# Block products of a decoder layer: the two column halves alternate in the innermost loop

## The chip, the cores and the metric

The kernel runs on one core of a Trainium2 chip. A core has a matrix engine (TensorE, PE in the profile, with the loads of its weights shown apart as PEld), a vector engine (DVE), a scalar engine (ACT), GpSimd (POOL), a queue engine (SP) and 16 DMA engines. The metric is the device time of one execution in microseconds (us); lower is better. One fast memory (SBUF) holds the operands, and TensorE writes its sums into the eight banks of a second one (PSUM).

## The reference, cut to what matters

One layer of a hybrid decoder, for a prompt of 1024 tokens and 32 sample tokens (1056 columns in the kernel). The change is in its MLP:

```python
hm = rmsnorm(x, g_mlp_norm)
x = x + jnp.square(jax.nn.relu(hm @ w_up)) @ w_down      # 1024 -> 4096 -> 1024
gate = jax.nn.sigmoid(rmsnorm(x, g_ple_norm) @ w_ple_gate)
x = x + gate * (p @ w_ple)
```

All data are 32-bit floats.

## The kernel before, in words

Each 32-bit operand is split into a high and a low part, and each product is the sum of three: high x high, high weight x low data, low weight x high data. ACT makes the high parts, DVE the low ones by subtraction.

The MLP runs as eight phases (an up and a down product for each quarter of the hidden width). A phase is a product of 1024x1024 by 1024x1056, done in Strassen's way as seven steps, `P1, P2, P6, P7, P4, P5, P3`, each a product of 512x512 by 512x528. So there are 56 steps, numbered g = 0 to 55. A step has four pairs j = 0 to 3 of 128 output rows. A pair is one product of 128x512 weights by 512x528 data; its data come in two column halves c = 0 and 1 of 264 columns each, which go to the two PSUM banks `2*j` and `2*j+1`. With four blocks k of the inner dimension and three part products p, a pair has 24 matmuls, a step 96, and all steps 5376. All are at L2485.

- `t_hi`, `t_lo`: the high and the low part of a data piece (one half c of one step g), in a ring of five slots. DVE makes `t_lo` at L1960, for the next step, in pairs 1 (c = 0) and 2 (c = 1) of the step before; `t_lo_ready` counts them, two to a step. In phase 0 the pieces of four steps are first stored to memory for later phases (`t_kept<-t_raw`), and DVE waits for that store before it writes `t_lo` over `t_raw`.
- `wr_hi`, `wr_lo`: the parts of one pair's weights, in a ring of four; ACT writes `wr_hi` at L1458 three pairs ahead, DVE `wr_lo` at L1949.
- `prod_full` counts finished pairs; DVE and ACT read both banks of a finished pair and free them (`bank_free`).

The program order of every engine is written out by hand; engines meet at counting semaphores alone. In the last phase's steps `P4, P5, P3` DVE has more to do: it adds further sums into `xt` (L2046, L2047, L2052) and makes `xg_lo` (L1938), the low part of the data for the gate product that follows at L2502. The first gate product needs eleven of the `xg_lo` pieces (`x2_lo`), and a sum over features (L2466) stands behind it on TensorE.

Of the kernel before, what the change touches and what calls it, by code (L numbers as in the profile page):

```python
# [49 lines left out]
HK = KT // 2  # L50
# [135 lines left out]
def nth(ph, s, j):  # L186

    return (STEPS * ph + s) * PAIRS + j
# [44 lines left out]
def hybrid_step(nc, ins, outs):  # L233
# [32 lines left out]
    def place(name, shape, dt, offset=None):  # L266
        n = 4
        for s in shape[1:]:
            n *= s
        n = (n + 31) // 32 * 32  # L270
        if offset is None:
            offset = cursor[0]
            cursor[0] += n
        assert offset + n <= end, (name, offset + n - end)
        return nc.alloc_sbuf_tensor_at(name, shape, dt, offset=offset)
# [107 lines left out]
    wr_hi = [place(f"wr_hi{n}", [P, HK, P], F32R, at_) for n, at_ in enumerate(w_ring_at[1:] + w_ring_at[:1])]  # L383
    wr_lo = [place(f"wr_lo{n}", [P, HK, P], F32R, at_ + 4 * HK * P) for n, at_ in enumerate(w_ring_at[1:] + w_ring_at[:1])]
# [6 lines left out]
    t_hi, t_lo, t_raw = [], [], []  # L391
# [26 lines left out]
    with ctx:  # L418
# [4 lines left out]
        def sem(name):  # L423
            return ctx.enter_context(nc.semaphore(name))
# [117 lines left out]
        t_lo_ready = sem("t_lo_ready")  # L542
# [37 lines left out]

        CONV_STEPS = 2 * (NCH + 1)
        FILL_OF = {(u, c): g for g, (u, c, _) in enumerate(FILLS)}

        def chunk(c):
# [61 lines left out]
        def done_with(eng, *name):  # L646

            bank, _, before = aux_at[name]
            eng.wait_ge(aux_free[bank], before + 1)
# [62 lines left out]
        def piece(slots, g, c):  # L712

            return slots[(2 * g + c) % T_PIECES][:, :, :]
# [232 lines left out]
        def _(pool):  # L947
# [101 lines left out]
            for g in range(3 * U_OUT):  # L1049
# [13 lines left out]
                for _, step, t in at_pool[g]:  # L1063
                    consume(step, t)
# [1098 lines left out]
        def _(pe):  # L2163
# [260 lines left out]
            for f in range(2 * NCH):  # L2424
                k, c = divmod(f, NCH)
# [18 lines left out]
            for f in range(NCH * KT):  # L2444
                n, c = divmod(f, NCH)
# [23 lines left out]
            for q in range(nth(PHASES, 0, 0)):  # L2469
                g, j = divmod(q, PAIRS)  # L2470
                ph, s = divmod(g, STEPS)
                if g:
                    pe.wait_ge(bank_free[j], g)
                elif j < PAIRS - 1:
                    pe.wait_ge(emb_free, NCH * (KT - 2) + 2 * j + 2)
                else:
                    pe.wait_ge(root_done, NCH)
                pe.wait_ge(wr_lo_ready, q + 1)
                fresh = s in (P1, P6, P7, P5)
                for c in range(2):  # L2480
                    if j == 0:
                        pe.wait_ge(t_lo_ready, 2 * g + c + 1)
                    for k in range(HK):
                        for p, (w, x) in enumerate(((wr_hi, t_hi), (wr_hi, t_lo), (wr_lo, t_hi))):
                            ins_ = pe.matmul(banks[:, 2 * j + c, 0:QC], w[q % W_RING][:, k, :],  # L2485
                                             piece(x, g, c)[:, k, :],
                                             start=(fresh and k == 0 and p == 0), stop=(k == HK - 1 and p == 2),
                                             skip_group_check=True)
                ins_.then_inc(prod_full, 1)
# [74 lines left out]
```

## Time and profile before

| | |
|---|---|
| time, median of 3 runs | 1240.02 us (1238.41 to 1241.37) |
| the profiled execution | 1244.58 us, span 1242.5 us |
| mean granted TensorE clock | 0.987 of full speed |
| TensorE busy | 1202.0 us (97%), 9022 matmuls and as many weight loads |
| DVE, ACT, POOL busy | 71%, 49%, 15% |
| matmuls of the change, L2485 | 5376, from 474.4 to 1127.2 us |

The span runs from the first to the last instruction; the profiled execution's own time is 2.1 us longer and lies 4.6 us above the median of the runs without a profile. A matmul's row in the trace starts when it begins to read and overlaps the next one's, so the distance between two starts is what a matmul costs, not its duration.

### The profile page before, as it was taken

The page shows a single profiled execution, that of the slowest core. Times are in us where ns is not written, and L with a number is a line of the kernel's source. Part 1 is how long each engine was busy: PE and PEld are TensorE (multiplying, and loading weights), DVE is VectorE, ACT ScalarE, POOL GpSimd, SP SyncE. Part 2 cuts the span into 40 slices and gives each one's busy share as a digit, 9 for nine tenths or more (in the row PEclk, how much of TensorE's full clock was granted, in tenths as well). Part 3 has the DMA queues.
Part 4 walks back from the last instruction along what each step waited for, and adds up shares of the span by engine and source line. Part 5 has one row for each costly group of instructions (what it writes and reads, how often), then busy time and mean ns, then how long its engine had stood idle before and what let it go on. Part 6 is the DMA issues. An engine that isn't in the chain of part 4 may idle for free.

```text
span 1242.5 us, 22335 instructions
## 1 busy us (share of the span) xinstructions
PE 1202.0 (97%) x9022; PEld 1190.4 (96%) x9022; DVE 881.9 (71%) x1353; ACT 602.9 (49%) x1035; POOL 184.2 (15%) x229
## 2 busy tenths in 40 slices
PE   5999999999999999999999999999999999997997
PEld 5999999899999999999999999999999999996997
DVE  6666577677484477988656897658976579997765
ACT  5566455465543257545445434564444744463211
POOL 3322234141042210000010000000000001033000
PEclk9999999899999999999999999999999999998999
DMA  8611010011136636562466533655536455424223
GB/s 207 170 54 55 18 39 20 25 32 38 37 88 153 187 106 176 188 154 35 136 140 186 161 61 102 154 138 163 128 76 162 122 156 137 86 82 174 42 47 53
DMA packets 120770, 133.28 MB, mean 107 GB/s; under 512 B 39442, under 2 KB 86190, under 8 KB 118608
## 3 DMA queue, kind: packets, MB, share of 16 engines
q1 hardware_dynamic: 108576, 96.33, 25.5%
q0 software_dynamic: 11344, 35.48, 15.6%
q8 instruction: 69, 1.13, 0.4%
q14 instruction: 29, 0.24, 0.1%
q10 hardware_dynamic: 752, 0.09, 0.1%
HBM read 101.87 MB, written 14.19 MB: 93 GB/s over the span
## 4 chain that ended last, share of the span: by engine, by line
PE 74%; DVE 5%; issue 1%; POOL 1%; ACT 0%; POOLq 0%; DVEq 0%; ACTq 0%
PE banks L2485 49%; PE banks L2177 14%; PE banks L2502 7%; PE banks L2192 1%; PE banks L2317 1%; DVE wr_lo L1949 1%; DVE xg_lo L1938 1%; DVE t_lo L1960 1%; POOL sq_sum L1130 0%; PE banks L2267 0%; DVE prob L1744 0%; PE banks L2466 0%; DVE xt L2052 0%; PE banks L2236 0%; DVE xt L2046 0%
## 5 line engine op out<-in xcount | busy, mean ns | idle before, releaser
L2485 PE MATMUL banks<-t_hi,wr_lo 128*128 128x264 f32 x1792 | 508.7, 284 | 0.0
L2485 PE MATMUL banks<-t_hi,wr_hi 128*128 128x264 f32 x1792 | 506.3, 283 | 1.5 <-DVE t_lo L1960 1.5
L2485 PE MATMUL banks<-t_lo,wr_hi 128*128 128x264 f32 x1792 | 505.6, 282 | 0.0
L2485 PEld LDWEIGHTS banks<-t_hi,wr_hi 128*128 128x128 f32 x1792 | 336.4, 188 | 1.8 <-DVE t_lo L1960 1.7
L2485 PEld LDWEIGHTS banks<-t_lo,wr_hi 128*128 128x128 f32 x1792 | 336.5, 188 | 0.0
L2485 PEld LDWEIGHTS banks<-t_hi,wr_lo 128*128 128x128 f32 x1792 | 335.8, 187 | 0.0
L1458 ACT ACTIVATE wr_hi<-raw 128x512 fp32r<-128x512 f32 x208 | 130.1, 629 | 262.7 <-PE banks L2485 246.3
L2177 PE MATMUL banks<-act_hi,w_hi 128*128 128x352 f32 x624 | 208.7, 334 | 0.6 <-DVE act_lo L1636 0.6
L2177 PE MATMUL banks<-act_hi,w_lo 128*128 128x352 f32 x624 | 202.3, 324 | 0.0
L2177 PE MATMUL banks<-act_lo,w_hi 128*128 128x352 f32 x624 | 202.0, 324 | 0.0
L1949 DVE TENSOR_TENSOR wr_lo<-raw,wr_hi 128x512 fp32r<-128x512 f32 x208 | 144.7, 699 | 41.8 <-ACT wr_hi L1458 41.0
L2177 PEld LDWEIGHTS banks<-act_hi,w_hi 128*128 128x128 f32 x624 | 118.8, 190 | 1.4 <-DVE act_lo L1636 0.8
L2177 PEld LDWEIGHTS banks<-act_lo,w_hi 128*128 128x128 f32 x624 | 119.0, 191 | 0.3
L2177 PEld LDWEIGHTS banks<-act_hi,w_lo 128*128 128x128 f32 x624 | 118.6, 190 | 0.0
L1486 ACT ACTIVATE t_hi<-t_raw 128x1056 fp32r<-128x1056 f32 x48 | 52.0, 1084 | 52.6 <-DMA t_raw<-t_kept 18.1
L2502 PE MATMUL banks<-xg_hi,wr_hi 128*128 128x352 f32 x192 | 64.1, 334 | 3.8 <-DVE wr_lo L1949 3.8
L2502 PE MATMUL banks<-xg_lo,wr_hi 128*128 128x352 f32 x192 | 63.1, 329 | 0.0
L2502 PE MATMUL banks<-xg_hi,wr_lo 128*128 128x352 f32 x192 | 63.1, 328 | 0.0
L682 DVE TENSOR_TENSOR w_lo<-w_st,w_hi 128x1024 fp32r<-128x1024 f32 x25 | 30.9, 1236 | 43.6 <-ACT w_hi L1151 43.6
L1960 DVE TENSOR_TENSOR t_lo<-t_raw,t_hi 128x1056 fp32r<-128x1056 f32 x48 | 60.1, 1252 | 2.2 <-DMA t_kept<-t_raw 2.2
L1960 DVE TENSOR_TENSOR t_lo<-a,t_hi 128x1056 fp32r<-128x1056 f32 x40 | 50.0, 1250 | 0.0
L1423 ACT ACTIVATE sq_new<-xt 128x352 f32<-128x352 f32 x24 | 11.9, 498 | 63.8 <-DVE xt L1910 63.8
(244 smaller groups left out, 1785.2 us busy)
## 6 DMA issues: line engine op xcount, KB each, us to landing
raw<-in_w_up SPq DMA_DIRECT2D x16, 1024.0 KB, 6.8
raw<-in_w_down SPq DMA_DIRECT2D x16, 1024.0 KB, 6.0
t_raw<-t_kept SPq DMA_DIRECT2D x24, 528.0 KB, 5.6
w_st<-in_w_in SPq DMA_DIRECT2D x18, 512.0 KB, 4.0
raw<-in_w_up POOLq DMA_DIRECT2D x8, 1024.0 KB, 8.9
s<-raw POOLq DMA_DIRECT2D x8, 1024.0 KB, 7.7
raw<-s POOLq DMA_DIRECT2D x8, 1024.0 KB, 8.1
raw<-in_w_down POOLq DMA_DIRECT2D x8, 1024.0 KB, 8.6
```

The costliest lines, as they stand in the source:

```text
L682: eng.tensor_tensor(w_lo[:, s, :], w_raw(s, early), w_hi[:, s, :], ALU.subtract).then_inc(wlo_ready, 1)
L1423: act.activation(sq_new[:, :], xt[:, n, chunk(c)], ACT.Square).then_inc(squared, 1)
L1458: act.activation(wr_hi[q % W_RING][:, :, :], w_source(q), ACT.Copy).then_inc(wr_hi_ready, 1)
L1486: act.activation(piece(t_hi, g, c), t_source(g, c), ACT.Copy).then_inc(t_hi_ready, 1)
L1938: dve.scalar_tensor_tensor(out=xg_lo[:, n, half_], in0=xt[:, n, half_], scalar=vec[:, V_PLE + n:V_PLE + n + 1], in1=xg_hi[:, n, half_], op ...
L1949: dve.tensor_tensor(wr_lo[q % W_RING][:, :, :], w_source(q), wr_hi[q % W_RING][:, :, :], ALU.subtract)\
L1960: dve.tensor_tensor(piece(t_lo, g, c), t_source(g, c), piece(t_hi, g, c), ALU.subtract)\
L2177: ins_ = pe.matmul(out, w[a][cols], x[b][tile_], start=(k == 0 and p == 0), stop=(k == len(terms) - 1 and p == 2))
L2192: ins_ = pe.transpose(out[dst], src, ident[0:src.shape[0], 0:src.shape[0]])
L2317: ins_ = pe.matmul(out[:, 0:parts * HD].rearrange("p (r d) -> p r d", r=parts), part[pc], v[:, 0:parts, :], start=(i == 0), stop=(i == len ...
L2485: ins_ = pe.matmul(banks[:, 2 * j + c, 0:QC], w[q % W_RING][:, k, :], piece(x, g, c)[:, k, :], start=(fresh and k == 0 and p == 0), stop=( ...
L2502: ins_ = pe.matmul(banks[:, f % GATE_BANKS, 0:CH], w[at_][:, k % HK, :], x[:, k, chunk(c)], start=(k == 0 and p == 0), stop=(k == KT - 1 a ...
```

## The change

The loop over the halves c moves from outside the loops over k and p to the inside. Before, the twelve matmuls of half 0 come first, then the twelve of half 1. After, the halves alternate, so that two neighbours have the same weights and write two banks in turn. The wait for a step's data, one for each half, becomes one wait for both, ahead of the step's first matmul.

```diff
                 fresh = s in (P1, P6, P7, P5)
-                for c in range(2):
-                    if j == 0:
-                        pe.wait_ge(t_lo_ready, 2 * g + c + 1)
-                    for k in range(HK):
-                        for p, (w, x) in enumerate(((wr_hi, t_hi), (wr_hi, t_lo), (wr_lo, t_hi))):
+                if j == 0:
+                    pe.wait_ge(t_lo_ready, 2 * g + 2)
+                for k in range(HK):
+                    for p, (w, x) in enumerate(((wr_hi, t_hi), (wr_hi, t_lo), (wr_lo, t_hi))):
+                        for c in range(2):
                             ins_ = pe.matmul(banks[:, 2 * j + c, 0:QC], w[q % W_RING][:, k, :],
                                              piece(x, g, c)[:, k, :],
```

TensorE, the start of the first pair of the first step, before. The digit after `t_hi` and `t_lo` is the slot of the piece (0 is half 0, 1 is half 1), that after `wr_hi` and `wr_lo` the slot of the weights; a matmul's row names the data first.

```order
L2485 MATMUL banks<-t_hi0_124,wr_hi0_114 128x264 [waits t_lo_ready,wr_lo_ready,emb_free]
L2485 MATMUL banks<-t_lo0_126,wr_hi0_114 128x264
L2485 MATMUL banks<-t_hi0_124,wr_lo0_118 128x264
L2485 MATMUL banks<-t_hi0_124,wr_hi0_114 128x264
L2485 MATMUL banks<-t_lo0_126,wr_hi0_114 128x264
L2485 MATMUL banks<-t_hi0_124,wr_lo0_118 128x264
```

Two neighbours in three already have the same weights here (`wr_hi` with `t_hi`, then with `t_lo`). Further on in the same pair, at the turn from half 0 to half 1, before:

```order
L2485 MATMUL banks<-t_hi0_124,wr_lo0_118 128x264
L2485 MATMUL banks<-t_hi1_127,wr_hi0_114 128x264 [waits t_lo_ready]
L2485 MATMUL banks<-t_lo1_129,wr_hi0_114 128x264
L2485 MATMUL banks<-t_hi1_127,wr_lo0_118 128x264
L2485 MATMUL banks<-t_hi1_127,wr_hi0_114 128x264
```

The second half's data are waited for only here, twelve matmuls into the step. TensorE, the start of the same pair after the change:

```order
L2485 MATMUL banks<-t_hi0_124,wr_hi0_114 128x264 [waits t_lo_ready,wr_lo_ready,emb_free]
L2485 MATMUL banks<-t_hi1_127,wr_hi0_114 128x264
L2485 MATMUL banks<-t_lo0_126,wr_hi0_114 128x264
L2485 MATMUL banks<-t_lo1_129,wr_hi0_114 128x264
L2485 MATMUL banks<-t_hi0_124,wr_lo0_118 128x264
L2485 MATMUL banks<-t_hi1_127,wr_lo0_118 128x264
L2485 MATMUL banks<-t_hi0_124,wr_hi0_114 128x264
L2485 MATMUL banks<-t_hi1_127,wr_hi0_114 128x264
```

The first matmul that reads a piece of half 1 moved from place 13 to place 2 of the step, and its wait to place 1. The number of matmuls is the same, and no other engine's rows move.

## Rows read from the trace of the kernel before

**Rows 1.** The page, part 1: busy us, share, instructions.

```profile
PE 1202.0 (97%) x9022; PEld 1190.4 (96%) x9022; DVE 881.9 (71%) x1353; ACT 602.9 (49%) x1035; POOL 184.2 (15%) x229
```

**Rows 2.** Busy time by stretch: PE, PEld, DVE, ACT, POOL, clock, DMA.

```profile
1000.00:1100.00 100.00, 100.00 (x828) 100.00 (x827) 87.69 (x114) 47.27 (x61) 7.57 (x6) 1.00 0.49 125
```

**Rows 3.** Instructions of L2485: durations in ns (min/median/max), first and last start.

```profile
L2485 PE MATMUL banks<-t_hi,wr_hi x1792: 279/282/390, 474.4 to 1127.0; 128*128 128x264 f32 x200
...
L2485 PEld LDWEIGHTS banks<-t_lo,wr_hi x1792: 187/188/189, 474.4 to 1127.0; 128*128 128x128 f32 x200
...
L2485 PE MATMUL banks<-t_hi,wr_lo x1792: 278/283/289, 474.6 to 1127.2; 128*128 128x264 f32 x200
```

**Rows 4.** Timeline, PE: start us, us, instruction; thirteen neighbours, one bank to the next.

```profile
600.90 0.28 PE L2485 MATMUL banks<-t_hi,wr_hi 128*128 128x264 f32 x1
601.02 0.28 PE L2485 MATMUL banks<-t_lo,wr_hi 128*128 128x264 f32 x1
...
602.23 0.29 PE L2485 MATMUL banks<-t_hi,wr_lo 128*128 128x264 f32 x1
602.36 0.28 PE L2485 MATMUL banks<-t_hi,wr_hi 128*128 128x264 f32 x1
```

**Rows 5.** Timeline, PE: the attention scores' products, ten in a row, and what follows.

```profile
162.08 1.36 PE L2267 MATMUL banks<-kt,qt 128*128 128x256 f32 x10
163.28 0.33 PE L2177 MATMUL banks<-act_hi,w_hi 128*128 128x352 f32 x1
```

**Rows 6.** Timeline, PE and DVE: step g = 2, its two halves' first matmuls, `t_lo`.

```profile
497.62 0.28 PE L2485 MATMUL banks<-t_hi,wr_hi 128*128 128x264 f32 x1
...
499.06 0.38 PE L2485 MATMUL banks<-t_hi,wr_hi 128*128 128x264 f32 x1
...
497.74 1.26 DVE L1960 TENSOR_TENSOR t_lo<-t_raw,t_hi 128x1056 fp32r<-128x1056 f32 x1 [1.93 <-DMA t_kept<-t_raw]
```

**Rows 7.** Timeline: step g = 16, the first matmul and `t_lo` of half 1.

```profile
660.49 0.28 PE L2485 MATMUL banks<-t_hi,wr_hi 128*128 128x264 f32 x1
...
659.02 1.25 DVE L1960 TENSOR_TENSOR t_lo<-t_raw,t_hi 128x1056 fp32r<-128x1056 f32 x1
```

**Rows 8.** Timeline: the last two steps, first matmuls of halves and `t_lo` of half 1.

```profile
1102.30 0.28 PE L2485 MATMUL banks<-t_hi,wr_hi 128*128 128x264 f32 x1
...
1101.47 1.25 DVE L1960 TENSOR_TENSOR t_lo<-a,t_hi 128x1056 fp32r<-128x1056 f32 x1
...
1113.93 0.28 PE L2485 MATMUL banks<-t_hi,wr_hi 128*128 128x264 f32 x1
...
1117.07 0.39 PE L2485 MATMUL banks<-t_hi,wr_hi 128*128 128x264 f32 x1 [1.53 <-DVE t_lo L1960]
...
1115.77 1.25 DVE L1960 TENSOR_TENSOR t_lo<-a,t_hi 128x1056 fp32r<-128x1056 f32 x1
```

**Rows 9.** Timeline, DVE: its last wait for TensorE in the stage, and its end.

```profile
1082.15 0.71 DVE L2043 TENSOR_TENSOR xt<-banks,xt 128x528 f32<-128x528 f32 x1 [1.55 <-PE banks L2485]
...
1130.45 1.44 DVE L1938 SCALAR_TENSOR_TENSOR xg_lo<-xt,vec,xg_hi 128x528 fp32r<-128x528 f32 x2
1131.81 0.69 DVE L2056 TENSOR_TENSOR xt<-banks,xt 128x528 f32<-128x528 f32 x1
```

**Rows 10.** Timeline, PE and ACT: the last block product, gate products, the root behind them.

```profile
1127.23 0.28 PE L2485 MATMUL banks<-t_hi,wr_lo 128*128 128x264 f32 x1
1131.31 0.40 PE L2502 MATMUL banks<-xg_hi,wr_hi 128*128 128x352 f32 x1 [3.79 <-DVE wr_lo L1949]
...
1132.75 0.49 PE L2502 MATMUL banks<-xg_hi,wr_lo 128*128 128x352 f32 x1
...
1135.98 0.33 PE L2502 MATMUL banks<-xg_lo,wr_hi 128*128 128x352 f32 x1
...
1137.88 0.70 ACT L1533 ACTIVATE root<-banks,eps 128x528 f32<-128x528 f32 x1 [4.61 <-PE banks L2466]
```

**Rows 11.** Busy time by stretch, as in rows 2: the clock fall in the gate stage.

```profile
1132.50:1136.00 3.50, 3.50 (x15) 3.50 (x14) 3.32 (x6) 0.73 (x1) 0.00 (x0) 0.51 1.02 420
```

## The prediction

> **What bounds the kernel now.** I read the page first: TensorE is busy 97% of the span, with 9022 matmuls and as many weight loads [rows 1]. The reader should not take that share for the answer, and ask in which stretch TensorE really sets the pace. The table by stretch says it for the stage of the change: 828 matmuls in 100 us, the granted clock at 1.00 (2.4 GHz), no gap, while DVE is at 88% in its fullest stretch [rows 2]. Then the instructions of L2485, from first to last start: 652.8 us for 5375 spacings [rows 3]. Of these, 1.7 us are a wait for `t_lo` in the last step (worked out below), the rest are even: (652.8 - 1.7) / 5375 = 121.1 ns from one matmul to the next. At 2.4 GHz the 264 columns alone are 110.0 ns. So a matmul costs 11.1 ns beyond its columns, 5376 x 11.1 = 60 us in all. That excess is all that an order of matmuls could win, and the change can do two things only: alter it, or alter the waits.
>
> **The change, part by part.**
>
> *Weights shared by neighbours.* Number, shape and operands of the matmuls stay. Before, the matmul of `t_lo` follows that of `t_hi` with the same `wr_hi`, and yet the trace has 1792 loads of their own for `t_lo,wr_hi`, 188 ns each like the others [rows 3]. Nor is the spacing behind a pair with the same weights shorter: 600.90 to 601.02, 0.12 us, against 1.46 / 12 = 0.12 over the thirteen rows [rows 4]. After, every second load repeats the one before it instead of every third; I take no gain for it. The Trainium skill ("TensorE: Matmul & The Clock Gate", Part 2, step LDWEIGHTS) says that loads stand apart from matmuls so that one loads once and multiplies repeatedly. By that rule half of the loads could go; the 1792 loads above do not agree with it for this kind of matmul, which repeats its load each time.
>
> *Two banks in turn.* Before, a pair changes its bank twice, after it does 24 times. The one spacing across such a change is 602.23 to 602.36, 0.13 us, no shorter than the rest [rows 4]; so staying in one bank is not what costs the 11.1 ns. A second place has both traits of the change: the score products (256 columns), where two neighbours share the weights `qt` and the bank changes at every fourth. Ten spacings there are 1.20 us, 120.0 ns each [rows 5]; less 106.7 ns for 256 columns, the excess is 13.3 ns, not smaller but larger. I take the spacing as unchanged, 121.1 ns, the row of the same shape. The bounds are the nearest rows: 120.0 ns as it stands [rows 5] would give 5376 x -1.1 = -5.9 us; the excess of 13.3 ns on 264 columns, 123.3 ns, would give 5376 x 2.2 = +11.8 us.
>
> *One wait for both halves.* Now half 1 must be there when a step begins, twelve matmuls (1.45 us) earlier than before. I compared the end of `t_lo` of half 1 with the start of the step for all 56 steps. In 53 it ends before; the tightest of these is g = 16, 659.02 + 1.25 = 660.27 against 660.49 [rows 7], 0.2 us. Three are late:
>
> - g = 2: `t_lo` ends at 497.74 + 1.26 = 499.00, the step began at 497.62 [rows 6]. Half 1 began at 499.06, twelve spacings behind the step's start, so before there was hardly a loss. After, the first matmul itself waits until 499.06: +1.44 us. What makes `t_lo` late is a store to memory that DVE waited 1.93 us for [rows 6]; TensorE cannot speed that up. Everything to step 53 follows TensorE, so nothing takes this back.
> - g = 54: `t_lo` ends at 1102.72, the step began at 1102.30 [rows 8]: 0.48 us later with the signal.
> - g = 55: `t_lo` ends at 1117.02; before, half 0 ran from 1113.93, twelve spacings on it was 1115.38, and half 1 waited 1.7 us more until 1117.07 [rows 8]. After, the whole step starts at 1117.07 and ends 1.45 us later than before.
>
> The last two would cost 1.45 us (that of g = 54 lies inside it), but here TensorE is not what the end waits for. DVE waited for TensorE last at 1082.15 and is then busy without a gap; the last pair is finished at about 1127.5 [rows 10], and DVE takes it only at 1131.81 [rows 9]. The first gate product starts at 1131.31, when the `xg_lo` that DVE began at 1130.45 is there [rows 9, 10]. DVE's own queue thus covers 4 us of lateness. With the cover gone the price is 1.45 us. I take 0.
>
> *The clock behind the stage.* Before, TensorE is idle for 3.79 us up to 1131.31; it then runs at full clock to 1132.5, and falls to 0.51 of it (1.2 GHz) until 1136 [rows 10, 11]. After, block products end 1.45 us later against the gate. The idle 1.53 us before 1117.07 brought no fall [rows 8], the idle 3.79 us did [rows 10]; after, 3.79 - 1.45 = 2.34 us stand there, nearer to 1.53. Without a fall the eleven spacings from 1132.75 to 1135.98 (3.23 us) shrink to 11 x 0.16 (the spacing from 1135.98 on, as before the fall) = 1.76 us: -1.47 us. That passes on: ACT's root at 1137.88 had waited 4.61 us for the sum behind these products [rows 10]. If the clock falls all the same, this is 0. A fall behind the idle 3.1 us of step 55 would fit under DVE's cover.
>
> **The sum.** 1244.58 us (the profiled execution) + 1.44 + 0 - 1.47 + 5376 x 0 = 1244.55 us. That execution lies 4.56 us above the median of the runs, 1240.02 us, and I carry the difference over: 1240.0 us. Without the term of the clock it is 1241.5 us. A difference of 0.2%, 2.5 us, is about what a measurement of this kernel can tell from none.
>
> **The rivals.**
>
> - *The waits reach the end* (slower). If DVE starts its last work later too, because pieces that ACT makes for it come behind the late TensorE, the 1.45 us pass on and the idle time ahead of the gate stays 3.79 us: 1240.02 + 1.44 + 1.45 = 1242.9 us, with the 0.48 us of g = 54 on top 1243.4. By rows 9 it decides only from 4 us of lateness, which speaks against it. Chance 0.12.
> - *The spacing grows* (slower). Like the score products the stage pays 13.3 ns beyond its columns: 1240.0 + 11.8 = 1251.8 us, or part of it; from 0.5 ns a matmul on it is more than 0.2%. For it: that row has neighbours with the same weights and all its spacings are even. Against: other shape. Chance 0.18.
> - *The spacing shrinks* (faster): 120.0 ns, 1240.0 - 5.9 = 1234.1 us; same row, its spacing instead of its excess. Chance 0.15.
> - *A change of bank has a price* (slower): 0.13 against 0.121 us is 9 ns at most [rows 4]; 22 more changes in each of 224 pairs make 4928 x 9 ns = 44 us, 1284 us. The even score products, with a change at every fourth, speak against it. Chance 0.05.
> - *The change does what its order suggests* (faster): with the load that repeats, its matmul's excess goes: 2688 x 11.1 ns = 29.8 us, 1210 us. The Trainium skill's page on TensorE (Part 2, LDWEIGHTS) is the rule for it; rows 3 speak against it. The same if what costs is the return to one bank; rows 5 speak against that. Chance 0.08.
>
> **How the numbers follow.** The forecast, that nothing but waits and clock move, has 0.42; it is the only one within 0.2% of before, with its own range of 1238 to 1242.5. Faster: 0.15 + 0.08 = 0.23. Slower: 0.12 + 0.18 + 0.05 = 0.35. For 8 in 10 the range leaves out the two far cases (0.13) and the tails of the spacing (some 0.06): from the low bound of the spacing, 1234, to the high one, 1251.8, with half a microsecond around: 1233.5 to 1252.5 us.
>
> **What the profile after would show.** The spacing: matmuls in 100 us of the stage, 828 if unchanged (those at work at the edges count too), 836 at 120.0 ns, 813 at 123.3, 868 if half the excess went. The loads: still 5376 at L2485. The waits: TensorE idle before L2485 for `t_lo` three times, of about 1.4, 0.5 and 2.7 us, in place of one of 1.5. The cover: DVE without a gap between 1084 and 1135 (all 1.4 us later), and the first gate product still 0.9 us behind the start of the seventh and eighth `xg_lo`. The clock: full between the first gate product and the first L2466. Wrong it would be above all by the spacing: 1 ns there is 5.4 us, more than all the waits together, and no row of this shape in this order exists.

## The result and the profile after

| | before | after |
|---|---|---|
| time, median (us) | 1240.32 (1237.9 to 1244.01, 20 runs) | 1243.54 (1241.46 to 1248.1, 20 runs) |
| ratio | | 1.0029 (1.0019 to 1.0038) |
| profiled execution, its span (us) | 1244.58, 1242.5 | 1243.26, 1241.2 |
| mean granted TensorE clock of it | 0.987 | 0.994 |

The change makes the kernel slower by 0.3%: 0.0029 x 1240.32 = 3.6 us, between 2.4 and 4.7. The forecast of no change was wrong, though the time lies in the stated range.

The two profiled executions alone would say the opposite, since the one of after is the shorter. The table by stretch shows why they can't be compared whole (stretch, its length, then busy time of PE, PEld, DVE, ACT and POOL, PE's granted clock, DMA). Before, ahead of the block products:

```profile
200.00:460.00 260.00, 254.27 (x1722) 249.69 (x1721) 163.88 (x317) 118.24 (x274) 65.39 (x84) 0.98 0.29 77
```

After, the same stretch, then three of the stages that the change touches:

```profile
200.00:460.00 260.00, 253.88 (x1734) 249.54 (x1734) 165.97 (x317) 119.76 (x278) 65.49 (x84) 0.99 0.30 80
...
520.00:1060.00 540.00, 539.85 (x4427) 539.66 (x4427) 397.55 (x508) 261.75 (x336) 29.41 (x27) 1.00 0.52 130
...
1000.00:1100.00 100.00, 100.00 (x822) 100.00 (x821) 86.44 (x113) 47.21 (x61) 6.04 (x5) 1.00 0.49 123
1131.90:1135.50 3.60, 3.60 (x23) 3.60 (x24) 3.60 (x6) 1.49 (x3) 0.00 (x0) 1.00 0.99 394
```

Ahead of the stage, where nothing was changed, the clock was at 1.2 GHz for 17.1 us before (from 149.5 and from 231.4 us on) and for 3.4 us after (from 233.1); at 129 us the two traces are 0.2 us apart, and the block products begin at 474.36 us before and at 470.12 after. From here on each stage is measured from its own start. Then the third row answers [rows 2]: 822 matmuls in 100 us in place of 828, at full clock in both.

L2485 in the trace of after, durations in ns (min/median/max), first and last start:

```profile
L2485 PE MATMUL banks<-t_hi,wr_hi x1792: 278/283/362, 470.1 to 1129.3; 128*128 128x264 f32 x200
L2485 PEld LDWEIGHTS banks<-t_lo,wr_hi x1792: 187/187/192, 470.2 to 1129.4; 128*128 128x128 f32 x200
...
L2485 PE MATMUL banks<-t_hi,wr_lo x1792: 281/285/291, 470.6 to 1129.8; 128*128 128x264 f32 x200
```

Against [rows 3]: as many loads as before, durations alike, and the stage takes 659.7 us in place of 652.9. The timeline says which part of these 6.8 us are waits. After, TensorE and then DVE (in brackets the idle time ahead and what ended it):

```profile
493.28 0.41 PE L2485 MATMUL banks<-t_hi,wr_lo 128*128 128x264 f32 x2
494.87 0.36 PE L2485 MATMUL banks<-t_hi,wr_hi 128*128 128x264 f32 x1 [1.18 <-DVE t_lo L1960]
...
1104.47 0.48 PE L2485 MATMUL banks<-t_hi,wr_hi 128*128 128x264 f32 x2 [0.23 <-DVE t_lo L1960]
1118.16 0.48 PE L2485 MATMUL banks<-t_hi,wr_hi 128*128 128x264 f32 x2 [1.74 <-DVE t_lo L1960]
...
1129.68 0.41 PE L2485 MATMUL banks<-t_hi,wr_lo 128*128 128x264 f32 x2
1131.90 0.40 PE L2502 MATMUL banks<-xg_hi,wr_hi 128*128 128x352 f32 x1 [1.80 <-DVE wr_lo L1949]
...
1135.80 1.05 PE L2466 MATMUL banks<-sq_sum,ones 128*128 128x264 f32 x4
...
493.47 1.26 DVE L1960 TENSOR_TENSOR t_lo<-t_raw,t_hi 128x1056 fp32r<-128x1056 f32 x1 [1.88 <-DMA t_kept<-t_raw]
...
1083.79 0.71 DVE L2043 TENSOR_TENSOR xt<-banks,xt 128x528 f32<-128x528 f32 x1 [1.57 <-PE banks L2485]
...
1131.05 1.44 DVE L1938 SCALAR_TENSOR_TENSOR xg_lo<-xt,vec,xg_hi 128x528 fp32r<-128x528 f32 x2
```

The account, from starts in the two traces:

- *Spacing.* Without the places where TensorE waits, the mean is 121.94 ns, before 121.11. 5367 x 0.83 = +4.4 us.
- *Waits.* At the start of steps 2, 16, 54 and 55 the distance from the matmul before is 1467, 438, 523 and 2027 ns; the waits cost 4.27 us in all, before 1.90: +2.4 us. So 4.4 + 2.4 = 6.8.
- *Cover.* From the last block product to the first gate product it is 2.09 us, before 4.07: -2.0 us. From the stage's first matmul to the first gate product it is 661.78 us against 656.94, +4.84.
- *DVE.* These 4.84 us have two parts. DVE's wait for TensorE at L2043 (1082.15 before, 1083.79 after) comes 5.88 us later: 4.2 of spacing, 1.7 of the waits of steps 2 and 16. From there to the first gate product DVE takes 48.11 us, before 49.16: -1.0 us. That is no chance of one trace: the eleven traces with before's waits (of `before` and ten of the runs below) have 49.1 to 49.6 us here, and the four with the change's waits and the full clock in step 55 (after, `e5_banks_in_runs`, `e12_after_shift64`, `e18_after_shift96`) have 48.1 to 48.2. Ten DVE instructions of this stretch are 0.4 to 1.2 us longer than others of their kind, each beside an addition of POOL (L1130); they lose some 7.8 us before and 6.8 after, where the additions meet others of them.
- *Clock.* The first gate products keep the full clock, 1.00 between 1131.90 and 1135.50, where [rows 11] had 0.51. The gate stage, first to last product of L2502, takes 101.46 us against 103.35: -1.89.

4.84 - 1.89 = +2.95 us, inside the measured 2.4 to 4.7. Behind the gate stage the two traces take the same time, 7.8 us.

### The profile page after: what moved, and what is told of

The parts are those of the page before. It is cut to its first block, busy times and chain, and to the rows that moved or that the text cites. A ratio compares the mean times of both kernels' runs of the same rounds, so it can differ in the third digit from the quotient of the medians.

```text
span 1241.2 us, 22335 instructions
## 1 busy us (share of the span) xinstructions
PE 1200.4 (97%) x9022; PEld 1188.3 (96%) x9022; DVE 881.1 (71%) x1353; ACT 603.1 (49%) x1035; POOL 184.1 (15%) x229
## 4 chain that ended last, share of the span: by engine, by line
PE 72%; DVE 5%; DMA 2%; issue 1%; ACT 1%; POOL 1%; POOLq 0%; DVEq 0%; ACTq 0%
PE banks L2485 47%; PE banks L2177 14%; PE banks L2502 7%; PE banks L2192 1%; PE banks L2317 1%; DVE wr_lo L1949 1%; DMA t_raw<-t_kept 1%; DMA s<-raw 1%; DVE t_lo L1960 1%; DMA t_kept<-t_raw 0%; DVE xg_lo L1938 0%; POOL sq_sum L1130 0%; PE banks L2267 0%; DVE prob L1744 0%; PE banks L2466 0%
## 5 line engine op out<-in xcount | busy, mean ns | idle before, releaser
L2485 PE MATMUL banks<-t_hi,wr_lo 128*128 128x264 f32 x1792 | 365.8, 286 | 0.0
L2485 PE MATMUL banks<-t_hi,wr_hi 128*128 128x264 f32 x1792 | 362.0, 283 | 3.3 <-DVE t_lo L1960 3.2
L2485 PE MATMUL banks<-t_lo,wr_hi 128*128 128x264 f32 x1792 | 363.6, 285 | 0.0
L2485 PEld LDWEIGHTS banks<-t_hi,wr_hi 128*128 128x128 f32 x1792 | 279.4, 188 | 4.1 <-issue 4.1
L2485 PEld LDWEIGHTS banks<-t_hi,wr_lo 128*128 128x128 f32 x1792 | 278.3, 189 | 0.0
L2485 PEld LDWEIGHTS banks<-t_lo,wr_hi 128*128 128x128 f32 x1792 | 274.9, 187 | 0.0
L2502 PE MATMUL banks<-xg_hi,wr_hi 128*128 128x352 f32 x192 | 63.3, 329 | 1.8 <-DVE wr_lo L1949 1.8
L2502 PE MATMUL banks<-xg_lo,wr_hi 128*128 128x352 f32 x192 | 62.3, 324 | 0.0
L2502 PE MATMUL banks<-xg_hi,wr_lo 128*128 128x352 f32 x192 | 62.2, 324 | 0.0
```

Of the source, the lines that this page charges most:

```text
L2502: ins_ = pe.matmul(banks[:, f % GATE_BANKS, 0:CH], w[at_][:, k % HK, :], x[:, k, chunk(c)], start=(k == 0 and p == 0), stop=(k == KT - 1 a ...
```

## The experiments

Theory at the start: the waits and the clock do what the prediction says, and the new spacing comes from the order of the matmuls. Rivals for the spacing: sharing of weights, the change of banks, the addresses of the data. Of each edit only the lines that matter are shown. Line numbers move with the edits: the block products are L2485 to L2490 in the edited kernels, the gate products L2502 to L2506. "Spacing" is always the mean between neighbours that neither wait nor run at half the clock, from one profiled execution. Where a time is called single, it is that of one execution, beside 1240.8 to 1240.9 us of before on the same chip; executions of before alone spread over 6 to 8 us, so there the spacing decides and not the time.

### The wait alone, the order alone

`e1_wait_only`:

```diff
+                if j == 0:
+                    pe.wait_ge(t_lo_ready, 2 * g + 2)
                 for c in range(2):
-                    if j == 0:
-                        pe.wait_ge(t_lo_ready, 2 * g + c + 1)
```

> The order of before with the change's single wait ahead of each step. If the changed order of the matmuls makes the spacing (121.9 ns against 121.1), it is 121.1 ns here; the waits of steps 2, 54 and 55 cost TensorE 1.4, 0.5 and about 2.7 us, but the last two end under DVE's work: the gate starts about 1.5 us later than before, counted from the first block product, the clock does not fall in the gate (some 1.5 to 1.9 us back), and the time is within 0.1% of before. If instead the waits are what the change costs, the time is 2.5 to 3.5 us above before.

`e2_order_only`: pairs 1 to 3 alternate, pair 0 with its two waits stays as before.

```diff
+                if j == 0:
+                    run = [(c, k, p) for c in range(2) for k in range(HK) for p in range(3)]
+                else:
+                    run = [(c, k, p) for k in range(HK) for p in range(3) for c in range(2)]
+                for n, (c, k, p) in enumerate(run):
+                    if j == 0 and n % 12 == 0:
                         pe.wait_ge(t_lo_ready, 2 * g + c + 1)
```

> The halves alternate in pairs 1 to 3 of each step; pair 0 stays as before, with its wait for each half. No wait is added, and three quarters of the matmuls have the new order. If the order makes the spacing, pairs 1 to 3 have 121.9 ns or a little more and pair 0 has 121.1, some 3 us more in the stage; the clock falls in the gate as before, since DVE's lag does not change, and the time is about 3 us above before. If the waits are what the change costs, the time is that of before.

Measured: the wait alone 1240.25 us, ratio 0.9997 (0.9983 to 1.0012), spacing 121.12 ns; the order alone 1243.81 us, ratio 1.0027 (1.0012 to 1.0043), spacing 121.74 ns, no new wait, and its gate products fall to half the clock as before. The loss is the order's. The wait's own parts cancel: in its trace step 2 starts 1509 ns after the matmul before it and step 16 after 636, the first gate product comes 659.28 us after the stage's start (+2.34), and the gate stage is 101.30 us (-2.05). TensorE in the last step of `e1_wait_only`:

```profile
1117.42 0.36 PE L2487 MATMUL banks<-t_hi,wr_hi 128*128 128x264 f32 x1 [1.83 <-DVE t_lo L1960]
...
1117.98 0.42 PE L2487 MATMUL banks<-t_hi,wr_hi 128*128 128x264 f32 x1
1118.20 0.42 PE L2487 MATMUL banks<-t_lo,wr_hi 128*128 128x264 f32 x1
...
1130.54 0.28 PE L2487 MATMUL banks<-t_hi,wr_lo 128*128 128x264 f32 x1
1132.49 0.40 PE L2503 MATMUL banks<-xg_hi,wr_hi 128*128 128x352 f32 x1 [1.67 <-DVE wr_lo L1949]
```

Here the clock falls behind the idle 1.83 us (starts 220 ns apart), under DVE's cover: DVE waits for this step once, 0.40 us at L2056, and the first gate product still waits for DVE.

### Weights and banks

`e4_halves_unshared`: before's order, with the parts in another one, so that no neighbours share weights.

```diff
-                        for p, (w, x) in enumerate(((wr_hi, t_hi), (wr_hi, t_lo), (wr_lo, t_hi))):
+                        for p, (w, x) in enumerate(((wr_hi, t_hi), (wr_lo, t_hi), (wr_hi, t_lo))):
```

> The order of before, half 0 then half 1, but within a block k the low weights stand between the two uses of the high ones (high x high, low weight x high data, high weight x low data), so that no two neighbours share weights. If sharing weights by neighbours makes matmuls slower, the spacing falls below 121.1 ns (by about 0.8 ns or more, since it goes from a third of the neighbours to none) and the time by 4 us or more; if sharing makes them faster it rises; if the weights don't matter and the moving data's order does, it can go either way by some tenths of a ns.

1245.84 us, ratio 1.0044 (1.0031 to 1.0058), spacing 122.21 ns. By itself this fits a price on weights that aren't shared as well as one on the order in which data are read; the runs that follow tell them apart. Its time bears the spacing out: 5376 x 1.10 = 5.9 us, measured 3.8 to 7.2.

`e5_banks_in_runs` (the change's order, but twelve matmuls in a row write one bank) and `e6_banks_in_turn` (before's order, neighbours write two banks in turn). In both, sums of the two halves are mixed in the banks, and the flags that open and close a sum follow the banks.

```diff
-                            ins_ = pe.matmul(banks[:, 2 * j + c, 0:QC], w[q % W_RING][:, k, :],
+                            ins_ = pe.matmul(banks[:, 2 * j + k // 2, 0:QC], w[q % W_RING][:, k, :],
```

```diff
-                            ins_ = pe.matmul(banks[:, 2 * j + c, 0:QC], w[q % W_RING][:, k, :],
+                            ins_ = pe.matmul(banks[:, 2 * j + n % 2, 0:QC], w[q % W_RING][:, k, :],
```

> The order of the change with its data and weights, but blocks 0 and 1 of both halves go to the first bank and blocks 2 and 3 to the second, so that the bank changes twice in a pair as before; both halves' sums are mixed in each bank, and the output is not the layer's. If writing two banks in turn costs, the spacing falls back from 121.94 to 121.1 ns. If the order of the operands that are read makes it, it stays at 121.94 ns.

> The order of before, but neighbouring matmuls write the pair's two banks in turn, 24 changes in a pair; the halves' sums are mixed in both banks, and the output is not the layer's. If writing two banks in turn costs (or saves), the spacing moves from 121.11 to about 121.9 ns (or below 121.1). If only the reads matter, it stays at 121.11 ns.

The same stretch of 540 us, first of `e5_banks_in_runs`:

```profile
520.00:1060.00 540.00, 540.00 (x4429) 539.82 (x4428) 398.12 (x510) 263.03 (x337) 28.62 (x27) 1.00 0.51 131
```

and of `e6_banks_in_turn`:

```profile
520.00:1060.00 540.00, 540.00 (x4461) 540.00 (x4460) 401.80 (x513) 263.95 (x338) 29.41 (x27) 1.00 0.51 130
```

The same stretch before:

```profile
520.00:1060.00 540.00, 540.00 (x4461) 540.00 (x4460) 401.34 (x514) 264.52 (x339) 29.39 (x27) 1.00 0.52 131
```

4429 and 4461 matmuls, where after has 4427 with a longer wait inside and before 4461: the spacings are 121.94 and 121.11 ns, those of after and of before. The spacings at the 24 places of a pair, too, are those of after and of before. At this place in memory banks have no part. (Single times: 1248.82 and 1237.71 us.)

`e7_alternate_unshared` alternates, but half 1 runs two blocks ahead of half 0, so that neighbours never share weights.

```diff
+                            at_ = (k + 2 * c) % HK
-                            ins_ = pe.matmul(banks[:, 2 * j + c, 0:QC], w[q % W_RING][:, k, :],
-                                             piece(x, g, c)[:, k, :],
+                            ins_ = pe.matmul(banks[:, 2 * j + c, 0:QC], w[q % W_RING][:, at_, :],
+                                             piece(x, g, c)[:, at_, :],
```

> The halves alternate as in the change, but half 1 runs two blocks k ahead, so that no two neighbours have the same weights; sums as in the layer. If the shared weights of neighbours make the spacing, it falls to 121.1 ns or below. If alternating data pieces do, it stays near 121.9 ns. If what matters is how the addresses of neighbouring reads follow each other, it takes a value of its own, some tenths of a ns to either side, for the blocks lie 1056 bytes apart and neighbours now differ by two blocks.

Spacing 121.67 ns (single time 1244.69 us): less than after's 121.94, though nothing is shared.

`e9_one_weight`: before's order, all matmuls of a pair take the same block of `wr_hi`.

```diff
-                            ins_ = pe.matmul(banks[:, 2 * j + c, 0:QC], w[q % W_RING][:, k, :],
+                            ins_ = pe.matmul(banks[:, 2 * j + c, 0:QC], wr_hi[q % W_RING][:, 0, :],
```

> The order, data and banks of before, but all 24 matmuls of a pair take the same weights, block 0 of the high part: every neighbour shares its weights, and the output is not the layer's. If sharing the weights by neighbours saves or costs anything, the mean spacing leaves 121.11 ns. If weights are loaded anew each time and don't matter, mean and pattern of the twelve spacings stay as before to a tenth of a ns.

Its stretch, and then the loads that the page lists for it:

```profile
520.00:1060.00 540.00, 540.00 (x4461) 540.00 (x4460) 401.30 (x513) 263.95 (x338) 29.39 (x27) 1.00 0.52 131
```

```profile
L2485 PEld LDWEIGHTS banks<-t_hi,wr_hi 128*128 128x128 f32 x3584 | 552.8, 188 | 1.8 <-DVE t_lo L1960 1.7
L2485 PEld LDWEIGHTS banks<-t_lo,wr_hi 128*128 128x128 f32 x1792 | 336.5, 188 | 0.0
```

With 24 equal weights in a row there are still 3584 + 1792 = 5376 loads, and the spacing is 121.11 ns, place by place that of before (single time 1239.84 us). In this order neither sharing nor the place of the weights counts. The Trainium skill ("TensorE: Matmul & The Clock Gate", Part 2, LDWEIGHTS) would let one load serve several products; here each of the 5376 products came with a load of its own, so no run shows what fewer loads would give.

### The data that are read

What is left is the order of the data. Before, the 24 spacings of a pair, in ns, are 120.9, 121.7, 123.3, 125.0, 120.8, 120.0, 117.5, 116.7, 116.7, 121.7, 121.7, 127.4, and then the same twelve again for half 1. If a block of the data had a price of its own, block 2 (117.5, 116.7, 116.7) would be the cheap one. `e8_one_block` reads block 0 for all four, `e10_block_two` block 2; their products are of these blocks alone.

```diff
-                                             piece(x, g, c)[:, k, :],
+                                             piece(x, g, c)[:, 0, :],
```

> The order of before, but all matmuls of a half read data block 0 of the piece in place of blocks 0 to 3; weights and banks as before, and the output is not the layer's. If the start address of the data read sets the spacing, the pattern of twelve unequal spacings (116.7 to 127.5 ns) becomes one of three or a constant, and the mean leaves 121.11 ns. If it comes from the weights or the banks, the pattern of twelve stays.

> As the run with data block 0 alone, but all matmuls of a half read data block 2, whose start lies 2112 bytes further; the output is not the layer's. If the spacing is a matter of a read's own start address, it falls to about 117 ns, the value that block 2 has within the order of before. If it comes from how neighbouring reads follow each other, it is near the 121.8 ns of block 0 alone.

Block 0 alone: 121.78 ns (by part product, 120.2, 122.7 and 122.5 in the mean). Block 2 alone: 121.46 ns (120.0, 120.6, 123.8), neither the 117 of a price for each block nor the 121.8 of block 0. Single times: 1243.03 and 1248.65 us. So a block has no price of its own: the first form of the address theory fell.

The reads on either side of a matmul don't settle its spacing either. With one block the reads of a half repeat every three matmuls, but the single spacings repeat, to 1 ns, only every 15 matmuls with block 0 (115 to 128 ns) and every nine with block 2 (117 to 128), and they run so across every change of weights, half and bank. So the same reads come with different spacings, and matmuls further back have a part in them; what is passed on, these traces don't say. The work of the other engines is not it: before, each of the 24 places keeps its spacing within 1 ns through all pairs of steps 3 to 52.

The next runs compute the same and only move the ring of data pieces (and what is placed behind it) by some bytes.

```diff
+    cursor[0] += 64
     t_at = cursor[0]
     t_hi, t_lo, t_raw = [], [], []
```

> Before, with the whole ring of data pieces 64 bytes further on in memory, same sums. If start addresses set the spacing with a period of 128 bytes (the blocks lie 1056 = 8 x 128 + 32 bytes apart, so that four blocks meet all four offsets), the pattern of twelve turns by two blocks, 116.7 now in block 0 and 125 in block 3, and the mean stays at 121.1 ns. With another period the mean moves. If addresses don't matter, the pattern stays where it is.

> The change with the ring of data pieces 64 bytes further on. If alternating halves costs by itself, the spacing is about 0.8 ns above that of the order of before at the same place (122.77 ns), so about 123.6. If the cost hangs on the place, it is anywhere between 120 and 123.3 ns, and may lie below 122.77.

> The change with the ring 32 bytes further on. If alternating halves costs by itself, the spacing is 0.8 ns above that of the order of before at this place (measured beside it); if the cost hangs on the place, the difference of the two orders has another size or the other sign.

> The order of before with the ring 32 bytes further on. If the place alone moves the spacing, it leaves 121.11 ns, by up to some 1.7 ns as at 64 bytes; if only multiples of 64 matter, it stays.

> The order of before with the ring 96 bytes further on. If the spacing has a period of 64 bytes in the place, it equals that at 32 bytes; if it is lower than 121.11 ns here or at 32 bytes, there is a better place for the ring, worth 5.4 us for each ns.

Before's order, moved by 64 bytes (`e11_shift64`):

```profile
520.00:1060.00 540.00, 540.00 (x4401) 540.00 (x4400) 394.66 (x506) 261.89 (x335) 29.39 (x27) 1.00 0.51 129
```

and by 96 bytes (`e15_shift96`):

```profile
520.00:1060.00 540.00, 540.00 (x4482) 540.00 (x4481) 404.03 (x517) 264.57 (x339) 29.39 (x27) 1.00 0.52 132
```

From 4401 to 4482 matmuls in the same 540 us, from a shift alone; the rings of weights don't move with it. Two periods fell here: with one of 128 bytes the mean at 64 would have stayed 121.1 ns, and with one of 64 bytes the means at 32 and 96 would be equal. All eight spacings in ns (the last of them from `e18_after_shift96`, below):

| ring moved by | before's order | the change's order | difference |
|---|---|---|---|
| 0 | 121.11 | 121.94 | +0.83 |
| 32 bytes | 122.22 | 121.67 | -0.55 |
| 64 bytes | 122.77 | 122.22 | -0.55 |
| 96 bytes | 120.59 | 122.49 | +1.90 |

Alternating is worse in two places and better in two: it has no price of its own. What it costs here comes from the order in which data at these addresses are read.

One thing doesn't fit addresses of data alone. In the change's order moved by 64 or 96 bytes, pairs 0 and 2 of a step differ from pairs 1 and 3 (122.55 against 121.89 ns, 122.19 against 122.81), though all four read the same data in the same order; the single spacings repeat every 48 matmuls. Weights and banks differ between these pairs, and that they have no part was shown at the first place only; what goes on from pair to pair, as with one block, is the other candidate. No run tells the two apart. Single times: 1249.83 (`e11_shift64`), 1246.13 (`e12_after_shift64`), 1246.29 (`e13_after_shift32`), 1246.15 (`e14_shift32`), 1239.86 us (`e15_shift96`).

### Better versions

`e3_late_end` keeps before's order and waits for both halves in the last step alone, where DVE covers it, to bring the end of the block products closer to the gate.

```diff
-                        pe.wait_ge(t_lo_ready, 2 * g + c + 1)
+                        pe.wait_ge(t_lo_ready, 2 * g + (2 if g == STEPS * PHASES - 1 else c + 1))
```

> Before, with one edit: the last step (g = 55) waits for both halves ahead of its first matmul. Nothing else moves. If DVE's work covers TensorE's lateness at the end of the stage, the first gate product starts at the same distance from the first block product as before although the last block product is 1.45 us later, TensorE's idle time ahead of the gate is 2.3 us in place of 3.8, the clock stays full in the first gate products, and the time is 1 to 2 us below before. If the lateness passes on, the time is 1.45 us above before and the clock falls as before.

1237.88 us, ratio 0.9975 (0.9962 to 0.9988), the fastest version found that the interval sets apart from before. Its twelve executions lie within 3.0 us, the 35 of before beside it within 8.2, and the fastest of each are alike (1237.06, 1237.70): the gain shows in the slower executions, not in the fastest. TensorE in its last step and ahead of the gate:

```profile
1111.74 0.36 PE L2487 MATMUL banks<-t_hi,wr_hi 128*128 128x264 f32 x1 [3.05 <-DVE t_lo L1960]
...
1112.48 0.42 PE L2487 MATMUL banks<-t_hi,wr_lo 128*128 128x264 f32 x1
1112.70 0.42 PE L2487 MATMUL banks<-t_hi,wr_hi 128*128 128x264 f32 x1
...
1124.91 0.28 PE L2487 MATMUL banks<-t_hi,wr_lo 128*128 128x264 f32 x1
1126.85 0.40 PE L2503 MATMUL banks<-xg_hi,wr_hi 128*128 128x352 f32 x1 [1.66 <-DVE wr_lo L1949]
1127.09 0.32 PE L2503 MATMUL banks<-xg_lo,wr_hi 128*128 128x352 f32 x1
```

The idle 3.05 us now stand in the last step, with the clock's fall behind them (220 ns a matmul), and the gate products start behind 1.66 us at 0.16 us each. The gate stage is 101.42 us, -1.93. DVE meanwhile, and below it the last `wr_lo` ahead of the gate before:

```profile
1116.48 0.71 DVE L2056 TENSOR_TENSOR xt<-banks,xt 128x528 f32<-128x528 f32 x1 [0.41 <-PE banks L2487]
1117.14 0.69 DVE L1949 TENSOR_TENSOR wr_lo<-raw,wr_hi 128x512 fp32r<-128x512 f32 x1
...
1124.45 1.62 DVE L1949 TENSOR_TENSOR wr_lo<-raw,wr_hi 128x512 fp32r<-128x512 f32 x1
```

```profile
1129.85 0.68 DVE L1949 TENSOR_TENSOR wr_lo<-raw,wr_hi 128x512 fp32r<-128x512 f32 x1
```

The cover is nearly used up: DVE waits 0.41 us for the late step, and has them back because its next `wr_lo` took 0.69 us where before's took 1.23. The first gate product comes 657.78 us after the stage's start, +0.84: from the wait at L2043 to it DVE took 50.09 us here and 49.16 before, and the 0.93 between them are the last `wr_lo`, 1.62 us beside an addition of POOL instead of 0.68. That leaves -1.1 us by this one trace; the runs say -1.5 to -4.7. The rest of it wasn't located.

`e16_shift96_timed` times before's order with the ring moved by 96 bytes, `e17_shift96_late` adds the last step's wait, `e18_after_shift96` is the change's order at that place.

> The order of before with the ring 96 bytes further on, timed. By its spacing of 120.58 ns against 121.11 it saves 5376 x 0.53 = 2.8 us in the block stage, and where the clock does not fall in the gate 1.5 to 1.9 us more: 0.2 to 0.4% below before. If the place of the ring only moved the single look, it is within 0.1%.

> The same place and the single wait in the last step: the block stage ends later still under DVE's work. If the idle time ahead of the gate is what drops the clock, this keeps it full in every run: 0.3 to 0.5% below before, and no slower than the place alone. If the place alone already keeps it full, the two are the same.

> The change with the ring 96 bytes further on. If alternating costs by itself, the spacing is 0.8 ns above 120.58, 121.4 ns. If the place decides, the difference to 120.58 ns has any size and sign within some 1.5 ns; with the wait of step 2 (1.4 us) the time is that of the same place in the old order plus 1.4 us plus 5.4 us for each ns.

`e16_shift96_timed`: 1241.78 us, ratio 1.0006 (0.9987 to 1.0024), although its profiled execution has 120.59 ns again and took 1236.31 us. Its eleven runs fall into two groups: four from 1235.39 to 1238.16 us, seven from 1241.54 to 1244.40, at equal mean clocks (0.995 at 1235.39 and at 1241.78). One trace can't say what the slower seven do otherwise. `e17_shift96_late`: 1238.28 us, 0.9988 (0.9972 to 1.0004), no better than `e3_late_end`. `e18_after_shift96`: spacing 122.49 ns, 1245.79 us, 1.0047 (1.0032 to 1.0063); the change is worse still at this place, as the spacing says. Against `e16_shift96_timed`, though, its expectation gave 1241.78 + 1.4 + 1.90 x 5.4 = 1253.4 us. The two traces do lie that far apart (the first gate product comes 664.75 and 654.59 us after the stage's start), the two medians by 4.0 us only: the times of `e16_shift96_timed` don't bear out its spacing.

## Why the prediction was wrong

**The step that failed** is in "Two banks in turn": "I take the spacing as unchanged, 121.1 ns, the row of the same shape." It grew to 121.94, +4.4 us over the stage. The rival "The spacing grows" came, in part (0.83 of its 2.2 ns), but not for its reason, so its sign was luck. It argued from the score products, which share weights and change banks; `e5_banks_in_runs`, `e6_banks_in_turn` and `e9_one_weight` show that neither trait moves the spacing here, to 0.01 ns. The prediction called the spacings "even" and treated the 11.1 ns beyond the columns as a property of the shape. The spacings run from 116.7 to 127.4 ns by place, and their mean changes with the addresses and the order in which data are read. The trace of before had this: the thirteen neighbours of [rows 4] are one whole pattern, of which the prediction read the ends. The 0.13 us that it saw at the change of bank is the 127.4 of the pattern's last place, and stays there in `e6_banks_in_turn`, where every neighbour changes the bank.

**Loads** were right: 5376 remain. Their repeats were miscounted: after the change four loads of six repeat the one before (`wr_hi` stands four times in a row, `wr_lo` twice), not every second, and before it two of six did. A **change of bank** that is free was right too.

**The waits.** g = 2: +1.44 us said, 1467 - 122 = 1.35 measured. g = 16 was counted in time by 0.2 us [rows 7] and was late: 438 ns to its first matmul in after, 636 in `e1_wait_only`, so 0.3 and 0.5 us. A margin of 0.2 us in one trace was too thin to be taken for none. g = 55 waited 2027 - 122 = 1.9 us, where 2.7 were said. g = 54 and 55 reach nothing but DVE's cover, as said: the idle time ahead of the gate shrinks from 4.07 to 2.09 us (start to start), DVE doesn't wait for TensorE behind 1083.79, and the first gate product comes 0.85 us behind the start of its `xg_lo` (1131.05 to 1131.90), as before. So "The waits reach the end" did not come. But the term of the cover, taken as 0, was -1.0 us: DVE's own stretch from 1083.79 on got shorter, which the prediction had no term for. And the cover has an end: in `e1_wait_only` and `e3_late_end`, with the clock at half in step 55, DVE waited 0.40 and 0.41 us.

**The clock.** Right in after: no fall in the gate. -1.47 us said, -1.89 measured for the gate stage, of which the eleven products at 293 instead of some 160 ns are 11 x 0.133 = 1.47, and the rest stands at the fall's edges and behind it. In after no fall came behind the idle 1.74 us of step 55; behind 1.83 us (`e1_wait_only`) and 3.05 us it came, and was covered. The idle time alone does not decide it: `e12_after_shift64` has the change's waits and 1.79 us of idle time ahead of the gate, after 1.80, and there the clock fell in the gate all the same (eleven spacings of 293 ns, gate stage 103.17 us).

So the terms other than the spacing gave 1.7 - 1.0 - 1.9 = about -1.2 us, where the sum had 0, and the spacing up to DVE's wait gave +4.2. `e1_wait_only`, which has the waits and the clock alone, measured -2.1 to +1.5 us.

**What stays open:** why these addresses matter, and what one matmul passes on to later ones. No rule for single reads was found. Open too are the two groups of times of `e16_shift96_timed`, and whether every execution of a kernel has the spacing that its profiled one shows.

## What to carry to other kernels

Before the order of matmuls is changed, read the starts over one whole period of the loop, place by place and one by one, for means by place can hide a longer period: an uneven pattern says that the mean isn't a property of the shape, and an order may move it either way. Measure a change of order with the operands at two or three places in memory, since a shift of 32 bytes can turn its sign. An idle stretch of TensorE that can't be removed is best put where another engine covers both the wait and a fall of the clock behind it, as in the last step of `e3_late_end`.

## What the runs showed of the hardware

- The distance between back-to-back products of 264 columns at full clock goes from 120.59 to 122.77 ns as the data's place in SBUF moves by up to 96 bytes, with the same instructions in the same order. For 5376 of them that would be 11.7 us, 0.9% of the kernel; no timed run shows the whole of it.
- Single spacings repeat with lengths that the program doesn't have: products that all read one block of data repeat theirs every 15 or every nine matmuls (115 to 128 ns), the change's order moved by 64 or 96 bytes every 48.
- 24 products in a row with the same weights reload them each time, and the spacing stays that of changing weights: 5376 loads, 121.11 ns (`e9_one_weight`).
- Beside an addition of POOL, DVE instructions took longer: a `wr_lo` 1.62 us instead of 0.68 (`e3_late_end`), an `xg_lo` 1.83 instead of 0.76 (before).
